# A two-layer fp32 trunk on eight cores: a quarter of the last projection's weights multiplied unsplit

**Profiler page.** The page is one execution under the profiler, slowest core; times in us unless marked ns, Lnnn a source line. Parts: engine busy times, 40 slices in busy tenths (PEclk is TensorE's granted clock), DMA queues, the critical chain, the costliest instruction groups (busy, mean ns, idle before and its releaser), DMA issues.

```text
span 643.3 us, 10144 instructions; the slowest of 8 cores (642.1 to 643.3 us)
## 1 busy us (share of the span) xinstructions
PE 622.5 (97%) x4370; PEld 552.4 (86%) x4370; DVE 341.0 (53%) x447; ACT 295.6 (46%) x354; POOL 1.2 (0%) x9
## 2 busy tenths in 40 slices
PE   6999999999999999999999999999999999999787
PEld 5656999999999999998999965679999999999553
DVE  3788433356454252222322289973565564753997
ACT  4665325545439152222212267862534343344584
POOL 0000000000000000000000000000000000000000
PEclk8899999999999999999999999999999999999899
DMA  8999999459419833788549899999999999999990
GB/s 245 331 338 334 326 314 323 189 171 303 181 53 318 286 133 134 257 263 261 198 151 320 282 304 344 340 344 338 338 330 347 342 338 345 326 340 336 343 324 17
DMA packets 30735, 178.65 MB, mean 278 GB/s; under 512 B 3228, under 2 KB 7452, under 8 KB 10268
## 3 DMA queue, kind: packets, MB, share of 16 engines
q1 hardware_dynamic: 30320, 177.29, 82.7%
q10 hardware_dynamic: 372, 0.73, 0.5%
HBM read 177.48 MB, written 0.52 MB: 277 GB/s over the span
## 4 chain that ended last, share of the span: by engine, by line
PE 86%; DVE 9%; ACT 2%; DMA 1%; issue 1%; ACTq 0%; SPq 0%; DVEq 0%
PE ps L978 18%; PE ps L1189 18%; PE ps L1084 10%; PE ps L1146 9%; PE ps L1003 9%; PE ps L1065 8%; PE ps L1165 8%; DVE w_low L304 6%; PE ps L1112 2%; DMA ring<-w_wide 1%; PE ps L1100 1%; PE ps L1010 1%; PE ps L1015 0%; ACT w_high L403 0%; PE ps L1017 0%
## 5 line engine op out<-in xcount | busy, mean ns | idle before, releaser
L304 DVE TENSOR_TENSOR w_low<-ring,w_high 128x1024 fp32r<-128x1024 f32 x102 | 121.3, 1221 | 84.5 <-ACT w_high L403 84.3
L403 ACT CAST w_high<-ring 128x1024 fp32r<-128x1024 f32 x102 | 104.0, 1046 | 93.1 <-PE ps L978 50.0
L304 DVE TENSOR_TENSOR w_low<-late_ring,w_high 128x1024 fp32r<-128x1024 f32 x60 | 71.3, 1218 | 45.9 <-ACT w_high L403 45.8
L403 ACT CAST w_high<-late_ring 128x1024 fp32r<-128x1024 f32 x60 | 61.2, 1047 | 50.2 <-PE ps L1003 32.9
L1084 PE MATMUL ps<-qp,x_halves 128*128 128x288 f32 (+2 forms) x528 | 78.3, 297 | 0.0
L1165 PEld LDWEIGHTS ps<-u,ring 128*128 128x128 f32 x512 | 68.6, 191 | 3.0
L1084 PEld LDWEIGHTS ps<-qp,x_halves 128*128 128x128 f32 x528 | 69.1, 190 | 0.1
L1165 PE MATMUL ps<-u,ring 128*128 128x72 f32 x512 | 66.9, 266 | 0.0
L674 DVE SCALAR_TENSOR_TENSOR qp<-ps,prm,qp 128x360 fp32r<-128x360 f32 (+1 forms) x48 | 29.6, 618 | 63.8 <-ACT qp L430 63.7
L1146 PE MATMUL ps<-a,x_split 128*128 128x180 f32 (+5 forms) x432 | 63.3, 303 | 0.0
L1065 PE MATMUL ps<-q_scaled,ring 128*128 128x72 f32 x512 | 62.8, 271 | 0.1
(11 more groups left out here) (139 smaller groups left out, 708.8 us busy)
## 6 DMA issues: line engine op xcount, KB each, us to landing
ring<-w_wide SPq DMA_DIRECT2D x51, 1024.0 KB, 20.2
late_ring<-w_wide SPq DMA_DIRECT2D x29, 1024.0 KB, 22.6
ring<-w_k SPq DMA_DIRECT2D x16, 1024.0 KB, 14.1
ring<-w_v SPq DMA_DIRECT2D x16, 1024.0 KB, 11.1
late_ring<-w_n SPq DMA_DIRECT2D x16, 1024.0 KB, 21.7
ring<-w_n SPq DMA_DIRECT2D x13, 1024.0 KB, 20.5
ring<-w_g SPq DMA_DIRECT2D x8, 1024.0 KB, 7.8
last_a<-w_wide SPq DMA_DIRECT2D x5, 1024.0 KB, 23.8
```

The source lines that it names most:

```text
L304: return engine.tensor_tensor(wl[:, n % SPLITS, :], raw_part(w, i), wh[:, n % SPLITS, :].bitcast(F32), ALU.subtract)
L403: nc.scalar.copy(wh[:, n % SPLITS, :], raw_part(w, i)).then_inc(w_hi, 1)
```

**Timings so far.**

| what | before |
|---|---|
| median of 3 runs | 644.91 us |
| profiled execution, time / span of the slowest core | 645.1 / 643.3 us |
| mean granted TensorE clock, cores 0 to 7 | 0.988 to 0.995 |
| PE busy | 622.5 us (97%) |
| PEld busy | 552.4 us (86%) |
| DVE busy | 341.0 us (53%) |
| ACT busy | 295.6 us (46%) |
| HBM read | 177.48 MB, 277 GB/s over the span |

**Computes.**

```python
def short_conv_mixer(xn, w_in, conv_w, conv_b, w_out):
    b_gate, c_gate, u, gate = jnp.split(xn @ w_in, 4, axis=-1)
    cu = c_gate * u
    y = lax.conv_general_dilated(cu, conv_w[:, None, :], window_strides=(1,),
                                 padding=[(CONV_WIDTH - 1, 0)],
                                 dimension_numbers=('NWC', 'WIO', 'NWC'),
                                 feature_group_count=SC_WIDTH) + conv_b
    return (b_gate * y * jax.nn.silu(gate)) @ w_out
```

**Patch.** In each block of layer 1's output projection the fourth piece (k-tiles 12 to 15) is no longer split. TensorE multiplies it as it landed, in fp32, with `f` of the last convolution group in fp32 (64 columns) as the stationary side and 512 weight columns moving; the products add to the upper 64 rows of the block's bank, in the last block to a bank of their own. Four such products per block replace 16 fp32r products (of the last block's two end halves: 12). They stand between the halves in blocks 1 and 2, behind them in blocks 0 and 3. The split of f's last group goes. In blocks 1 and 2 the whole piece is loaded second. The last piece is loaded in four parts of 256 KB, each with a semaphore, instead of two of 512 KB.

```diff
--- before.py
+++ after.py
@@ -83,7 +83,9 @@
 C, U = range(STAGES)
 W_OUT1 = W_IN1 + STAGES * (D // WIDE)
 W_END = W_OUT1 + D // WIDE
-END_HALVES = 2
+WHOLE = PIECES - 1
+WHOLE_KT = KT // PIECES
+WHOLE_BEHIND = (HALVES - 3, 1, 1, HALVES - 3)
 SCRATCH = 256
 CONV_OPS = 3 * GROUP + 1
 
@@ -133,7 +135,9 @@
     for stage in range(STAGES * (D // WIDE)):
         own, native = wide(W_IN1 + stage), natives(stage)
         late += own + native if stage == 0 else [what for pair in zip(own, native) for what in pair]
-    late += [what for w in range(W_OUT1, W_END) for what in wide(w)]
+    for m in range(D // WIDE):
+        pieces = wide(W_OUT1 + m)
+        late += pieces if m in (0, D // WIDE - 1) else [pieces[0], pieces[WHOLE]] + pieces[1:WHOLE]
 
     order = [(what, n % SLOTS) for n, what in enumerate(early)]
     first = len(order)
@@ -156,6 +160,21 @@
 LOADS, SLOT_OF = [what for what, _ in ORDER], [i for _, i in ORDER]
 LOAD_OF = {what: n for n, what in enumerate(LOADS)}
 BEFORE = [[m for m in range(n) if SLOT_OF[m] == SLOT_OF[n]] for n in range(len(LOADS))]
+
+
+def is_split(w, i):
+
+    return w < W_OUT1 or i < 2 * WHOLE
+
+
+SPLIT_OF = {what: n for n, what in enumerate((w, i) for w in range(W_END) for i in range(HALVES) if is_split(w, i))}
+
+WIDE_HALF = list(SPLIT_OF)
+
+
+def split_end(w):
+
+    return sum(is_split(v, i) for v in range(w + 1) for i in range(HALVES))
 
 
 def wait(engine, semaphore, value):
@@ -252,7 +271,8 @@
         xq_landed = [sem(f"xq_landed{i}") for i in range(2)]
         xk_landed = [sem(f"xk_landed{i}") for i in range(X_RAW)]
         xd_landed = [sem(f"xd_landed{t}") for t in range(TB)]
-        own_landed, end_landed, stored = sem("own_landed"), sem("end_landed"), sem("stored")
+        own_landed, stored = sem("own_landed"), sem("stored")
+        end_landed = [sem(f"end_landed{k}") for k in range(WHOLE_KT)]
         consts, filled = sem("consts"), sem("filled")
         xq_gained, xq_hi, xq_lo = sem("xq_gained"), sem("xq_hi"), sem("xq_lo")
         own_squared, own_ssq = sem("own_squared"), sem("own_ssq")
@@ -271,6 +291,7 @@
         o_done, y_ready, y_hi, y_lo = sem("o_done"), sem("y_ready"), sem("y_hi"), sem("y_lo")
         x1_ready, x1_summed, x1_t = sem("x1_ready"), sem("x1_summed"), sem("x1_t")
         x1_gained, x1_hi, x1_lo = sem("x1_gained"), sem("x1_hi"), sem("x1_lo")
+        whole_done = sem("whole_done")
         gate1_act, bg_ready, cs_ready, cu_ready = sem("gate1_act"), sem("bg_ready"), sem("cs_ready"), sem("cu_ready")
         bg_t, conv_steps, f_hi, f_lo = sem("bg_t"), sem("conv_steps"), sem("f_hi"), sem("f_lo")
         n_done, c_ready, rs_diag, rs_spread, rs_copied = (sem(n) for n in ("n_done", "c_ready", "rs_diag", "rs_spread", "rs_copied"))
@@ -331,8 +352,10 @@
             def wait_used(what):
 
                 kind, g, i = what
-                if kind == "wide":
-                    sp.wait_ge(w_lo, HALVES * g + 2 * i + 2)
+                if kind == "wide" and not is_split(g, 2 * i):
+                    sp.wait_ge(whole_done, g - W_OUT1 + 1)
+                elif kind == "wide":
+                    sp.wait_ge(w_lo, SPLIT_OF[g, 2 * i + 1] + 1)
                 elif kind == "k":
                     sp.wait_ge(qp_ready, len(CHUNKS) * (g + 1))
                 elif kind == "g":
@@ -361,8 +384,9 @@
                 if n < len(LOADS) - 1:
                     sp.dma_start(slot(what), source(what)).then_inc(landed[SLOT_OF[n]], 16)
                 else:
-                    sp.dma_start(slot(what)[:, 0:PART], source(what)[:, 0:PART]).then_inc(landed[SLOT_OF[n]], 16)
-                    sp.dma_start(slot(what)[:, PART:PIECE], source(what)[:, PART:PIECE]).then_inc(end_landed, 16)
+                    for k in range(WHOLE_KT):
+                        columns = slice(WIDE * k, WIDE * (k + 1))
+                        sp.dma_start(slot(what)[:, columns], source(what)[:, columns]).then_inc(end_landed[k], 16)
 
                 kind, kt, _ = what
                 if kind == "k":
@@ -394,11 +418,9 @@
         def _(act):
             def w_high(n):
 
-                w, i = divmod(n, HALVES)
+                w, i = WIDE_HALF[n]
                 if i % 2 == 0:
                     wait_landed(act, ("wide", w, i // 2))
-                if n == HALVES * W_END - 1:
-                    act.wait_ge(end_landed, 16)
                 wait(act, w_used, n - SPLITS + 1)
                 nc.scalar.copy(wh[:, n % SPLITS, :], raw_part(w, i)).then_inc(w_hi, 1)
 
@@ -564,7 +586,7 @@
 
             def move_low(n, w, bank):
 
-                act.wait_ge(w_used, HALVES * (w + 1) - (END_HALVES if w == W_END - 1 else 0))
+                act.wait_ge(w_used, split_end(w))
                 act.wait_ge(*((low_added, n) if n > 0 else (x1_summed, D // WIDE)))
                 nc.scalar.copy(sq1[0:OWN, :], ps[OWN:2 * OWN, bank, :]).then_inc(low_moved, 1)
 
@@ -584,7 +606,8 @@
             for w in range(W_OUT0, W_END):
                 for i in range(HALVES):
                     if w > W_OUT0 or i >= SPLITS:
-                        w_high(HALVES * w + i)
+                        if is_split(w, i):
+                            w_high(SPLIT_OF[w, i])
                     if W_OUT0 < w <= W_IN1 and i == 3:
                         x1_square(w - W_OUT0 - 1)
                     if W_OUT0 < w <= W_IN1 and i == (6 if w < W_IN1 else 4):
@@ -603,8 +626,6 @@
 
                         if stage == GATE and j > 0 and i == 1:
                             f_high(j - 1)
-                        if w == W_OUT1 and i == 5:
-                            f_high(j)
                     if w > W_OUT1 and i == 3:
                         m = w - W_OUT1 - 1
                         move_low(2 * D // WIDE + m, w - 1, BANKS_OUT1[m])
@@ -614,7 +635,7 @@
         def _(dve):
             def w_low(n):
                 dve.wait_ge(w_hi, n + 1)
-                low_part(nc.vector, n, *divmod(n, HALVES)).then_inc(w_lo, 1)
+                low_part(nc.vector, n, *WIDE_HALF[n]).then_inc(w_lo, 1)
 
             def inverse_rms(chain, sums, inv):
 
@@ -906,17 +927,19 @@
                 nc.vector.tensor_tensor(x1[0:OWN, columns], sq1[0:OWN, :], x1[0:OWN, columns], ALU.add).then_inc(low_added, 1)
                 dve.wait_ge(low_added, n + 1)
                 if m < D // WIDE - 1:
+                    dve.wait_ge(whole_done, m + 1)
                     nc.vector.tensor_tensor(x1[0:OWN, columns], ps[0:OWN, BANKS_OUT1[m], :], x1[0:OWN, columns], ALU.add).then_inc(out_ready, 1)
                 else:
                     nc.vector.tensor_tensor(x1[0:OWN, columns], ps[0:OWN, BANKS_OUT1[m], :], x1[0:OWN, columns], ALU.add).then_inc(low_added, 1)
                     dve.wait_ge(low_added, n + 2)
-                    dve.wait_ge(w_used, HALVES * W_END)
+                    dve.wait_ge(whole_done, D // WIDE)
                     nc.vector.tensor_tensor(x1[0:OWN, columns], ps[0:OWN, BANK_END, :], x1[0:OWN, columns], ALU.add).then_inc(out_ready, 1)
 
             for w in range(W_OUT0, W_END):
                 for i in range(HALVES):
                     if w > W_OUT0 or i >= SPLITS:
-                        w_low(HALVES * w + i)
+                        if is_split(w, i):
+                            w_low(SPLIT_OF[w, i])
                     if W_OUT0 < w <= W_IN1:
                         m = w - W_OUT0 - 1
                         if i == added_part(m):
@@ -958,7 +981,6 @@
                                 conv(j, 2)
                             if i == 5:
                                 conv(j, 3)
-                                f_low(j)
                     if w > W_OUT1 and i == 3:
                         out_add(w - W_OUT1 - 1)
             out_add(D // WIDE - 1)
@@ -981,21 +1003,24 @@
                     if m == 3 * PART_KT - 1:
                         last.then_inc(w_used, 1)
 
-            def wide_end(w, i, bank, xs):
-
-                n = HALVES * w + i
-                pe.wait_ge(w_lo, n + 1)
-                for k in range(PART_KT):
-                    kt = PART_KT * i + k
-                    high, low = (xs[:, kt, OWN * part:OWN * (part + 1)] for part in range(2))
-                    columns = slice(WIDE * k, WIDE * (k + 1))
-                    last = three(ps[0:OWN, bank, :], high, low, wh[:, n % SPLITS, columns], wl[:, n % SPLITS, columns],
-                                 i == HALVES - END_HALVES and k == 0, i == HALVES - 1 and k == PART_KT - 1)
-                last.then_inc(w_used, 1)
-
+            def whole(m, k):
+
+                what = ("wide", W_OUT1 + m, WHOLE)
+                at_end = m == D // WIDE - 1
+                if k == 0:
+                    pe.wait_ge(conv_steps, CONV_OPS * (D // WIDE))
+                if at_end:
+                    pe.wait_ge(end_landed[k], 16)
+                elif k == 0:
+                    wait_landed(pe, what)
+                last = nc.tensor.matmul(ps[0:OWN, BANK_END if at_end else BANKS_OUT1[m], :], f[:, k, :, :].rearrange("p a n -> p (a n)"),
```

(17 more changed lines are left out.)

**Effect.** New time over old: 1.0019, so close to no change.

| what | before | after |
|---|---|---|
| median, in 13 runs each | 645.10 us | 646.31 us |
| all runs | 644.60 to 645.62 us | 645.14 to 647.49 us |
| ratio to the kernel before | | 1.0019, 95% interval 1.0012 to 1.0027 |
| profiled execution, time / span of the slowest core | 645.1 / 643.3 us | 645.99 / 644.1 us |
| PE busy | 622.5 us | 627.9 us |

The kernel became slower by 0.19%, where 0.6% faster was forecast.

What follows compares the result with a forecast made beforehand. VectorE bounds the kernel after 595 us; after the change TensorE does, at 9.1 us a block. The terms reach 639.0 us, 0.4 for the clock gives span 639.4, and 1.6 more gives 641.0 us; range 638.8 to 643.4 us.

Steps and rivals of the forecast that it cites:

- VectorE sets the pace before, and no more after: After 595 us TensorE waits for VectorE's 10.4 us a block; with the change VectorE needs 8.2 us.
- TensorE becomes the limit with 9.1 us a block: Last projection, per block: six halves 5.7 us plus a whole fp32 piece 3.4 us, above VectorE by 1 us.
- the warm-up's rate: Nine fp32 instructions of 128 columns took 0.95 us, 0.105 us each; by columns 0.42 us for 512, 3.4 us a piece.
- halves and fp32 products cost the same wherever they stand: Blocks after 603 us: 5.7 us of halves and 3.4 us of fp32 work simply add, with no term for switching.
- The sum: From half 5 of the first block at 602.89 us through 607.2, 634.5 and 635.7 to 639.0 us, before the clock allowance.
- The low clock at 0.4 us: Granted clock of 0.54 in 607 to 610.4 us, formerly hidden behind VectorE: up to 1.6 us, entered as 0.4.
- The wait in the last block, 1.2 us: Last block: six halves run without fp32 work between; TensorE waits some 1.2 us for VectorE, whose two additions fall there.
- The rival by columns: fp32 instructions cost as 72-column ones by the column: 0.78 us for 512, 6.3 us a piece, about 652 us; slower 0.05.

**Why the prediction was wrong.**

The forecast was 641.0 us (638.8 to 643.4), with 0.90 for faster; measured were 646.31 us, 1.0019 of the kernel before.

**The main cause, outright.** VectorE set the pace of the last projection by splitting its weights. Taking a quarter of that away moved the limit to TensorE, which was loaded with dearer work at the same time: a piece costs it 3.59 us in fp32 against 1.9 us as two fp32r halves. With half of the fp32 products left out the kernel took 638.5 us. What was left of the gain was eaten by two costs, one new and one that TensorE's slack had hidden. The new one is the alternation of fp32 and fp32r work, worth 1.6 us: with the products of a block in a row the kernel took 644.7 us. The hidden one is the low clock that follows on TensorE's idle time in block 0, worth 2.0 us: with the idle gaps filled it took 644.3 us. With both edits together it took 643.5 us, faster than before by 0.22%. (By the ratios to the kernel before, timed beside each, the two are worth 1.3 and 1.8 us.)

**That VectorE sets the pace before, and no more after: right.** TensorE's waits for `w_low` behind 603 us fell from 5.5 to 1.1 us on core 0.

**That TensorE becomes the limit with 9.1 us a block: right in kind, too small.** Blocks 1 and 2 took 10.45 us each on a core with a full clock, against the 10.4 us that VectorE had taken before, so they gained nothing. The fp32 product was priced by the warm-up's rate at 0.84 us; it takes 3.59/4 = 0.90 us, which makes 0.8 us for four pieces. (The eight fp32r products of two halves are what a piece's four fp32 products replace in blocks 0 to 2, not sixteen, as the text on the change has it.) The page "FP8 and Floating Point Precision" of the Trainium skill, in TensorE Precision Notes, has true fp32 as four passes through the array; this trace agrees nearly, with 0.90 us against 0.237 us for an fp32r product of the same width.

**That halves and fp32 products cost the same wherever they stand: the first step that failed.** The sum put the alternation at nothing. Between fp32r halves a pair of them costs 1.00 + 1.13 us instead of 0.90 + 0.94 us. For eight pairs that is 2.3 us. With six of the eight undone blocks 1 and 2 were 1.9 us shorter on core 0, of which VectorE took 0.7 us back in the last block.

**The low clock at 0.4 us: the second step that failed, and the one that made the kernel slower.** The prediction saw a granted clock of 0.54 in 607 to 610.4 us of one core, took it for a possible 1.6 us, and put in a quarter, since TensorE would idle less ahead. But that core was one of the two least hit: the others had the low clock for up to 10.2 us, and on all but that core it began by 602.7 us, behind gaps of 1.55 and 0.66 us that the change leaves as they are. On the slowest core of the changed kernel half 5 and block 0's whole piece took 2.08 + 5.58 us against 1.19 + 3.58 us on a core with a full clock: 2.9 us. And the time is the slowest core's: from the end of the native pieces to the last product the cores of the kernel before took 45.2 to 45.8 us, those of the changed kernel 44.6 us without the low clock and up to 47.6 us with it. So even with a full clock the change saved only 0.6 us. In the profiled execution five of its eight cores were hit. All eight had the low clock in the kernel before, where it was paid out of TensorE's waiting for VectorE; with it removed there the kernel took 644.5 us instead of 644.9.

The page "TensorE: Matmul & The Clock Gate" of the Trainium skill, in Part 1, says that the lower state is the default and that activity releases it, and that where the change falls differs from run to run. The trace agrees: 0.50 followed on the idle stretches and went while TensorE worked without a gap, and in the changed kernel it began between 599.9 and 602.0 us on five cores and not at all on three.

**The wait in the last block, 1.2 us: right.** It was 1.1 us; the two halves behind it took 2.33 us instead of 1.9, since VectorE paces them.

**The sum.** From the start of half 5 in block 0 to the last product the forecast had 32.8 us, and the slowest core took 39.4 us: 2.9 us of low clock, 2.3 us of alternation, 0.8 us of fp32 price and 0.6 us for half 5 at 1.19 us and the last two halves make 6.6 us. The 0.4 us set aside for the clock go off, and this core came out of the stage ahead 1.5 us sooner than the one of before that was read: 4.7 us, the 644.1 us of span against the forecast 639.4. The rest of the 5.3 us lies outside this span: the profiled execution took 645.99 us, the median is 646.31.

**The rival by columns, 0.78 us for an fp32 instruction of 512 columns: wrong.** It is 3.59/8 = 0.45 us.

**What to carry to other kernels.**

When a change takes work off the engine that sets a stage's pace, price the next engine as it will then run: its switches between kinds of work, and every slow clock that its slack has hidden so far, counted on the slowest of all cores and not on the one that is read. Where the new limit is close to the old one, such terms decide the sign: here 9.1 us a block was forecast, 10.4 us was the old pace, and 10.45 us was measured. An idle gap of TensorE ahead of a stretch that it limits can be worth filling with products nobody reads: here it gained 2.0 us, and 0.4 us, not clear of nothing, where VectorE set the pace.

**What the runs showed of the hardware.**

Alternating costs: an fp32 product (64 stationary columns, two instructions) between halves of four fp32r products costs 0.29 us more for the pair than either kind of work alone (2.13 against 0.90 + 0.94 us). With the products in a row the six halves behind them took 0.99 us each, which leaves 0.25 us. The runs show it by place only; which part of the switch it is (the loading of stationary columns, or the first instruction behind a change of kind) was not told apart.

The low clock's place is not the kernel's alone: in one execution of the changed kernel three of eight cores had none in this stage, and the others had it for 3.4 to 6.8 us; in the kernel before all eight had it, for 3.4 to 10.2 us. Fill of 2.2 us in the two gaps (18 instructions) kept the clock at 1.00 on all cores in the changed kernel. In the kernel before 34 instructions in three gaps did so. How little fill would do was not tried.
